# LayerNorm of a convolution branch: sums of channel groups and of their squares formed on VectorE

### Which function is being tuned?

```python
def _conformer_conv(val, gate, buf, w, b, ln_g, ln_b):
    glu = val * jax.nn.sigmoid(gate)
    c, new_buf = _causal_dwconv(glu, buf, w, b)
    cf = c.astype(jnp.float32)
    mu = jnp.mean(cf, axis=-1, keepdims=True)
    var = jnp.mean(jnp.square(cf - mu), axis=-1, keepdims=True)
    n = (cf - mu) * lax.rsqrt(var + EPS) * ln_g.astype(jnp.float32) + ln_b.astype(jnp.float32)
    return jax.nn.silu(n).astype(val.dtype), new_buf

# _layer: h = RMSNorm(x); u = h @ w_in; conformer branch and Gated DeltaNet branch;
#         x += concat @ w_out; gated FFN with a depthwise convolution (3);
#         x += (p @ w_ple) * sigmoid(x @ w_ple_gate)
```

### What was edited?

For the first 512 columns of each block (`r == 0`), the squares are taken on ScalarE in the `cconv` units, right after each group's bias. VectorE, in the `cconv` units of groups 1 to 3, adds the group to a running sum in `sg[1]` and its square to a running sum in `sqt[0]`. TensorE then does one fp32 product of the sum and one of the sum of squares. The range of 128 columns in block 3 stays as it was.

```diff
@@ TensorE, unit ("ln", b, 0, r)
                 om = take("lnm", b, r, readers=2)
-                for k in range(4):
-                    pe.wait_ge(*drained("cconv", b, k, r))
-                    ins = pe.matmul(om[:, 0:n], lhsT=odiv_f[:], rhs=conv_rows(r, n)[:, k, :], start=k == 0, stop=k == 3)
-                ins.then_inc(*fills("lnm", b, r))
-                oq = take("lnq", b, r)
-                for k in range(4):
-                    pe.wait_ge(*done("lnsq", b, k, r))
-                    ins = pe.matmul(oq[:, 0:n], lhsT=odiv_f[:], rhs=sqt[k % 2][:, 0:n], start=k == 0, stop=k == 3)
-                    if k < 3:
-                        ins.then_inc(*sig("lnsq_used", b, k, r))
-                ins.then_inc(*fills("lnq", b, r))
+                if r == 0:
+                    pe.wait_ge(*done("lnsum", b, 3))
+                    pe.matmul(om[:, 0:n], lhsT=odiv_f[:], rhs=sg[1][:, 0:n], start=True, stop=True).then_inc(*fills("lnm", b, r))
+                    oq = take("lnq", b, r)
+                    pe.wait_ge(*done("lnsqsum", b, 3))
+                    pe.matmul(oq[:, 0:n], lhsT=odiv_f[:], rhs=sqt[0][:, 0:n], start=True, stop=True).then_inc(*fills("lnq", b, r))
+                else:
...
@@ ScalarE, unit ("cconv", b, k, 3), after the bias of the group
+                        if r == 0:
+                            if k == 0:
+                                act.wait_ge(*junk_users[-1])
+                            if k == 1 and b:
+                                act.wait_ge(*done("lnn", b - 1, last_range(b - 1)))
+                            if k >= 2:
+                                act.wait_ge(*done("lnsqsum", b, k - 1))
+                            act.wait_ge(*drained("cconv", b, k, r))
+                            if ns:
+                                act.wait_ge(*drained("cconvs", b, k))
+                            act.activation(out=sqt[k > 0][:, 0:c1], in_=conv_rows(r, c1)[:, k, :], func=AF.Square).then_inc(*sig("lnsq", b, k, r))
@@ ScalarE, unit ("ln", b, 0, r)
-                if u[2] == 0:
+                if u[2] == 0 and r:
@@ VectorE
+            elif kind == "cconv" and u[3] == 3:
+                k, n = u[2], rngs(b)[0][1]
+                if k:
+                    cv = conv_rows(0, n)
+                    dve.wait_ge(*drained("cconv", b, k, 0))
+                    if ns:
+                        dve.wait_ge(*drained("cconvs", b, k))
+                    if k > 1:
+                        dve.wait_ge(*done("lnsum", b, k - 1))
+                        dve.wait_ge(*done("lnsqsum", b, k - 1))
+                    dve.tensor_tensor(out=sg[1][:, 0:n], in0=cv[:, 0, :] if k == 1 else sg[1][:, 0:n], in1=cv[:, k, :], op=ALU.add).then_inc(*sig("lnsum", b, k))
+                    dve.wait_ge(*done("lnsq", b, k, 0))
+                    dve.tensor_tensor(out=sqt[0][:, 0:n], in0=sqt[0][:, 0:n], in1=sqt[1][:, 0:n], op=ALU.add).then_inc(*sig("lnsqsum", b, k))
```

More of the change, by code:

```diff
@@ L720, in pe_program @@
                 om = take("lnm", b, r, readers=2)
-                for k in range(4):
-                    pe.wait_ge(*drained("cconv", b, k, r))
-                    ins = pe.matmul(om[:, 0:n], lhsT=odiv_f[:], rhs=conv_rows(r, n)[:, k, :], start=k == 0, stop=k == 3)
-                ins.then_inc(*fills("lnm", b, r))
-                oq = take("lnq", b, r)
-                for k in range(4):
-                    pe.wait_ge(*done("lnsq", b, k, r))
-                    ins = pe.matmul(oq[:, 0:n], lhsT=odiv_f[:], rhs=sqt[k % 2][:, 0:n], start=k == 0, stop=k == 3)
-                    if k < 3:
-                        ins.then_inc(*sig("lnsq_used", b, k, r))
-                ins.then_inc(*fills("lnq", b, r))
+                if r == 0:
[5 more added lines that the diff above has]
+                else:
+                    for k in range(4):
+                        pe.wait_ge(*drained("cconv", b, k, r))
+                        ins = pe.matmul(om[:, 0:n], lhsT=odiv_f[:], rhs=conv_rows(r, n)[:, k, :], start=k == 0, stop=k == 3)
+                    ins.then_inc(*fills("lnm", b, r))
+                    oq = take("lnq", b, r)
+                    for k in range(4):
+                        pe.wait_ge(*done("lnsq", b, k, r))
+                        ins = pe.matmul(oq[:, 0:n], lhsT=odiv_f[:], rhs=sqt[k % 2][:, 0:n], start=k == 0, stop=k == 3)
+                        if k < 3:
+                            ins.then_inc(*sig("lnsq_used", b, k, r))
+                    ins.then_inc(*fills("lnq", b, r))
                 for name in ("lnm", "lnq"):
```

### Where does the old version spend its time?

One profiled execution on the slowest core, in us unless ns is written; L12 is line 12 of the kernel. 1 busy time (PEld: TensorE's weight loads), 2 busy tenths in 40 slices (PEclk: granted clock), 3 DMA queues, 4 the chain that ended last, 5 costly groups with the idle time before them and its releaser, 6 DMA issues.

```text
span 1711.6 us, 30603 instructions; the slowest of 8 cores (1691.6 to 1711.6 us)
## 1 busy us (share of the span) xinstructions
PE 1418.4 (83%) x9328; PEld 786.2 (46%) x9328; DVE 749.7 (44%) x1330; ACT 598.5 (35%) x1103; POOL 606.2 (35%) x1044
## 2 busy tenths in 40 slices
PE   3866653798898998797989986997898997799995
PEld 2444543344455544343545543554454543355442
DVE  2344354521466545412555544412566535433315
ACT  2532241233444413244434332335444413133204
POOL 3423353174545310373445101552444401333200
PEclk9988786899899999898999987998899999799998
DMA  8431004732443475722434767412324366545361
GB/s 193 84 63 31 1 16 170 142 68 50 81 83 73 105 144 124 145 50 50 80 75 78 150 119 170 78 26 40 66 53 80 67 121 145 130 89 99 71 113 66
DMA packets 31161, 153.66 MB, mean 90 GB/s; under 512 B 3872, under 2 KB 8992, under 8 KB 17184
## 3 DMA queue, kind: packets, MB, share of 16 engines
q0 software_dynamic: 18720, 113.94, 37.3%
q1 hardware_dynamic: 12288, 37.77, 6.7%
HBM read 250.81 MB, written 15.55 MB: 156 GB/s over the span
## 4 chain that ended last, share of the span: by engine, by line
PE 66%; issue 10%; ACT 7%; DVE 7%; DMA 6%; POOL 3%; DVEq 1%; SPq 0%; ACTq 0%; POOLq 0%
PE pb L922 17%; PE pb L955 10%; PE pb L698 7%; PE pb L618 6%; PE pb L936 5%; DMA xt<-x_p 3%; PE pb L981 2%; PE pb L630 2%; PE pb L603 2%; PE pb L607 1%; PE pb L793 1%; PE pb L812 1%; DMA xt<-x_s 1%; PE pb L798 1%; PE pb L728 1%
## 5 line engine op out<-in xcount | busy, mean ns | idle before, releaser
L922 PE MATMUL pb<-hTf,wr 128*128 128x512 bf16 x1408 | 348.8, 395 | 4.0 <-DVE hTa L1268 1.8
L922 PEld LDWEIGHTS pb<-hTf,wr 128*128 128x128 bf16 x1408 | 136.1, 101 | 149.8 <-issue 26.9
L955 PE MATMUL pb<-wr,uniA 128*128 128x512 bf16 x704 | 159.5, 384 | 8.6 <-issue 5.8
L698 PE MATMUL pb<-cbp,dgc 128*128 128x512 bf16 (+2 forms) x620 | 132.4, 353 | 25.6 <-POOL dgc L1692 24.9
L1772 POOL TENSOR_TENSOR dgf<-ident_b,consts_sb 128x384 bf16<-128x384 bf16 x176 | 141.4, 826 | 0.0
L618 PE MATMUL pb<-hTa,wr 128*128 128x512 bf16 x512 | 129.3, 399 | 6.6 <-DVE qkT L1402 3.5
L1692 POOL TENSOR_TENSOR dgc<-ident_b,consts_sb 128x1024 bf16<-128x1024 bf16 x64 | 119.1, 1869 | 41.1 <-PE pb L700 24.6
L1572 POOL TENSOR_TENSOR small<-small,mhalf 128x1 f32<-128x1 f32 x51 | 28.3, 556 | 271.1 <-DVE small L1253 185.8
L955 PEld LDWEIGHTS pb<-wr,uniA 128*128 128x128 bf16 x704 | 68.6, 99 | 89.7 <-issue 13.7
L1199 ACT ACTIVATE sig<-pb,consts_sb 128x512 f32<-128x512 f32 x110 | 68.4, 623 | 95.1 <-PE pb L936 74.8
L698 PEld LDWEIGHTS pb<-cbp,dgc 128*128 128x128 bf16 x620 | 57.9, 101 | 83.6 <-issue 36.2
(11 more groups left out here) (335 smaller groups left out, 2608.7 us busy)
## 6 DMA issues: line engine op xcount, KB each, us to landing
wr<-w_up POOLq DMA_DIRECT2D x44, 1024.0 KB, 8.4
wr<-w_in POOLq DMA_DIRECT2D x24, 1024.0 KB, 9.9
wr<-w_down POOLq DMA_DIRECT2D x16, 1024.0 KB, 9.2
xt<-x_p SPq DMA_DIRECT2D x17, 512.0 KB, 13.0
wr<-w_out POOLq DMA_DIRECT2D x8, 1024.0 KB, 8.6
wr<-w_pg POOLq DMA_DIRECT2D x8, 1024.0 KB, 9.1
y_p<-uniC SPq DMA_DIRECT2D x16, 512.0 KB, 3.6
uniC<-x_p SPq DMA_DIRECT2D x13, 512.0 KB, 6.8
```

The lines of the kernel that those rows point to most:

```text
L698: ins = insp = pe.matmul(o[:, 0:n], lhsT=dgc[g % 2][:, jj, :], rhs=cbp[:, k, c0 + j:c0 + j + n], start=j == 0, stop=j == CK - 1)
L922: ins = pe.matmul(o[:, 0:c1 - c0], lhsT=wbuf(("wu", b, i))[:, kc, q * 128:(q + 1) * 128], rhs=htf(c0, c1)[:, kc, :], start=kc == 0, stop=k ...
L955: ins = pe.matmul(bank("down", b, h, t), lhsT=act_rows(t * 128, t * 128 + 128)[:, k0 + kk, :], rhs=wbuf(("wd", b, h, g))[:, kk, :], start= ...
```

### How long did it take before?

| quantity | value |
|---|---|
| time, median of 3 runs | 1707.39 us (1706.39 to 1726.14) |
| profiled execution, its own time | 1712.59 us |
| its span, slowest core | 1711.6 us (cores 1691.6 to 1711.6) |
| PE busy | 1418.4 us (83%), 9328 instructions |
| PEld busy | 786.2 us (46%) |
| DVE busy | 749.7 us (44%), 1330 instructions |
| ACT busy | 598.5 us (35%), 1103 instructions |
| POOL busy | 606.2 us (35%), 1044 instructions |
| chain that ended last | PE 66%, issue 10%, ACT 7%, DVE 7%, DMA 6%, POOL 3% |

### What happened to the run time?

Run time went up by 1.8%.

The changed kernel is slower. It took 1741.45 and 1744.37 us, against 1706.39, 1707.39 and 1726.14 us before; the ratio on record is 1.0179, 95% interval 1.0097 to 1.0261. A second comparison on one chip gave 1.0148 (1.0124 to 1.0171), about 25 us. (In some executions of either kernel one die ran at a lower clock; they are left out of the times and ratios here.)

A forecast was written before the change was run, and what follows sets the result against it. TensorE was taken to bound the kernel where the change acts in blocks 1 to 3. Those give 16.5 us and take about 16; with block 0's delays against its saving, about -1 us: 1708 us, between 1698 and 1720.

The forecast's parts named there:

- About 5.5 us leave each block: LayerNorm of each block: eight fp32 products become two, 7.17 us becomes 1.7; 22 us over four blocks if block 0 gives as much.
- TensorE waits twice a block for `sqb`: After groups 1 and 2, blocks 1 to 3: `sqb` behind bias, square, second sum; 2.8 us a wait, about 16 in all.
- the first sum: VectorE's sum after groups 1 and 2: not among the listed parts of the 2.8 us wait; the second sum was, at 0.68.
- The clock: Idle TensorE could lower its clock: 2 us for each of six waits would make about 1718 us; left out of the sum.
- Behind group 3 the sums are ready about when TensorE comes: Blocks 1 to 3, group 3: no `sq` unit stands behind it, and the sums are ready about when TensorE comes.
- Block 0: three holds of 1 to 2 us against at most 5.5 us: Block 0: three holds of VectorE delay the delta-rule chain by 1 to 2 us each, against at most 5.5 us saved.
- The sum: Whole kernel: blocks 1 to 3 give 16.5 us and take about 16; with block 0, a change of about -1 us.

### Why was the prediction wrong?

The forecast was no change that matters, 1708 us between 1698 and 1720; measured were 1728 to 1744 us, 1.5 to 1.8% slower than before: outside that range, though within 2%. The main cause is the place of the new sums in VectorE's order: ahead of a short instruction (`sqb`, the squares of a tile of channels) that TensorE needs next. With only the sums of channel groups 1 and 2 moved behind that instruction in blocks 1 to 3, and all work kept, the kernel took 1690.6 to 1693.4 us, 1.0% faster than before. TensorE had waited there six times for about 4 us, 23.8 us in all, and its clock fell behind each wait, which cost 16.9 us more on the slowest core.

- **"About 5.5 us leave each block": right.** The LayerNorm's hold on TensorE fell from 7.17 to 1.79 us in block 1, 5.4 us, and by 5.4 and 5.5 in blocks 2 and 3. In block 0 it gave 4.1.
- **"TensorE waits twice a block for `sqb`": right in place, too small in size.** The term was 2.8 us a wait; it measured 4.05 (3.8 in block 3), 23.8 us in all on the slowest core against the 16 predicted. The term that was mis-sized is the first sum. The prediction put it beside ScalarE's square and so outside the path. It took 2.07 us in place of 0.68 because GpSimd was building diagonal weights. The timeline of the kernel before shows that work, two instructions from 390.96 to 394.74 us, across the very place where the sum of group 2 was to stand. With GpSimd held back for its duration it took 0.69 and the wait was 2.78 us, the predicted size.
- **The clock was priced as a rival and left out of the sum: this is the step that failed most.** The prediction named it, 2 us for each wait and about 1718 us, and gave it little weight. It came in each of blocks 1 to 3, and larger: the stretches behind the six waits took 16.9 us more on the slowest core, 1.7 to 4.8 us a wait. Behind the first wait of block 1, for one, 13.33 us of TensorE's work at a granted clock of 1.00 became 18.09 us at 0.73. The prediction's own rows held the warning, seven products in 3.15 us after a wait of 3.55 us where eight took 1.89. The Trainium skill, page "TensorE: Matmul & The Clock Gate", section "What's actually happening", says that the clock has two states, 1.2 and 2.4 GHz, and that the throttled one is the default, which activity releases. The trace agrees: the first 5 us behind that wait ran at 0.50, the 5 us from 10 us behind it at 1.00.
- **"Behind group 3 the sums are ready about when TensorE comes": right.** TensorE went into the first product of block 1 with no wait that the profile shows, and waited 0.4 us in block 2; that sum, with GpSimd idle, took 0.69 us.
- **"Block 0: three holds of 1 to 2 us against at most 5.5 us": right.** On the slowest core it came to its LayerNorm 3.9 us later and won 4.1 us there.
- **The sum.** Predicted: 22 - 16 - block 0's 3 to 6 us, or -1 us. Measured on the slowest core: 49.3 lost in the projections of blocks 1 to 3 (23.8 waits, 16.9 the stretches behind them, 8.6 elsewhere), 16.3 won back, block 0 even: +33 us, beside a difference of the profiled spans of 31.7. By the mean of the eight cores 42.8 us were lost, which leaves +26.5.

How much hangs on the wait and how little on the added work: the kernel before, with nothing but a wait of VectorE in that place, took 1737.9 to 1744.3 us. That is slower even than the changed kernel beside it (1728.1 to 1736.9 us), which has the waits too but saves most of the fp32 products. The collision with GpSimd is a second, smaller cause: with it removed from the sums, and with the side effect that it hit another product in block 3, the kernel took 1722.9 to 1732.1 us, 1.2% slower than before against 1.5%. The intervals of the two (1.0087 to 1.0144, 1.0124 to 1.0171) overlap, so what the collision costs in the whole time is not shown; that it lengthened the first sum by 1.4 us is.

What stays open are the 8.6 us that the slowest core lost in blocks 1 to 3 away from the six waits. Of these 2.3 are a wait for an input tile at the start of block 2 that this core did not have before. Some are a lower clock behind waits that both kernels have (in block 3 sixteen products took 4.02 us in place of 2.34). That either of them follows from the change is not shown.

### What carries over to other kernels?

Work given to an engine that is half idle is not free if the engine is in order: ask what stands behind it in that engine's program, and who waits for that. Here the place of two sums in each of six units was worth 40 us, and all that the fp32 products gave at the best place tried was 16. And where the engine that waits is TensorE at full clock, a wait costs more than its length. Here 23.8 us of waits cost 40.7 on the slowest core (1.7 times), and in the kernel with the wait alone 16.6 us of them cost 31.7 by the mean of the cores (1.9 times).

### What did the runs show of the hardware?

- A sum of two SBUF operands on VectorE waits while GpSimd builds its diagonal weights: 0.69 us alone, 1.94 to 2.11 beside it in blocks 1 to 3, and 1.50 in block 0, where it began later in GpSimd's instruction. It is not slowed in proportion: it started at 378.98, GpSimd ended at 380.51 and it ended at 381.05. VectorE's square of 128 columns in bf16, 0.21 us alone, took 1.93 beside a GpSimd instruction of 1.96 us; that of 512 columns, 0.43 alone, took 1.67. The Trainium skill, page "SBUF — State Buffer", section "Who interferes with whom", says that a VectorE instruction with two SBUF inputs contends with a GpSimd instruction that reads SBUF, and that the loser is blocked; the rows agree.
- TensorE's clock fell to the lower level (0.50) behind every one of the 96 waits of 3.8 to 4.05 us at the `sq` units that two profiles of the changed kernel hold on their eight cores (a piece at 0.50 within 12 us behind the wait). By the same count it fell behind 40 of the 48 waits of 2.62 and 2.84 us in the kernel with the wait alone. It fell behind none of the 16 waits of 1.09 us in the kernel with the sums moved behind `sqb`, and in blocks 1 and 2 of the kernel before, where TensorE did not wait there, at none of the 32 places.
- The cost went with what TensorE did behind the wait. Where sixteen fp32 matmuls of 4 columns came first, the stretch became 4.4 and 4.8 us longer; where full-width products came at once, 1.7 us. In block 3 of the kernel before the clock fell behind twenty such narrow matmuls with no wait ahead of them, on six of the eight cores; on core 5 the projection behind them took 2.89 us in place of 1.89.
